# A hybrid attention layer on eight cores: scores of both kv heads as 64-row matmul pairs, one product for the meta keys, last norms dealt to three engines

**Profile.** How to read it: one execution, slowest core, us unless ns; L and a number is a source line. 1 busy time by engine, 2 the same in 40 slices (tenths; PEclk the granted TensorE clock), 3 DMA queues, 4 the chain that set the end, 5 groups by cost and what they waited for, 6 DMA issues and landing times.

```text
span 1511.3 us, 26898 instructions; the slowest of 8 cores (1504.6 to 1511.3 us)
## 1 busy us (share of the span) xinstructions
PE 1459.6 (97%) x9002; PEld 762.7 (50%) x9002; DVE 992.6 (66%) x1799; ACT 559.6 (37%) x1050; POOL 232.5 (15%) x242
## 2 busy tenths in 40 slices
PE   4979999989999999999999999999999999999997
PEld 2545554446444565446544464554644455454443
DVE  6676567656676767668676776767767676762735
ACT  4376433352333433334343443335233343331110
POOL 4121112210011101112011211111101110110101
PEclk9989999999999999999999999999999999999999
DMA  9983999966433563345533464344633454334643
GB/s 176 241 223 87 186 218 204 200 216 215 142 101 123 169 221 101 109 140 180 197 113 107 131 213 165 98 126 155 231 118 112 124 168 163 105 100 151 200 163 111
DMA packets 65568, 238.14 MB, mean 158 GB/s; under 512 B 7550, under 2 KB 7806, under 8 KB 65304
## 3 DMA queue, kind: packets, MB, share of 16 engines
q1 hardware_dynamic: 55068, 198.65, 41.1%
q0 software_dynamic: 10368, 37.79, 12.4%
HBM read 220.71 MB, written 38.80 MB: 172 GB/s over the span
## 4 chain that ended last, share of the span: by engine, by line
PE 88%; DMA 4%; DVE 3%; issue 2%; ACT 1%; POOL 1%; SPq 0%; DVEq 0%; POOLq 0%; ACTq 0%
PE PB L618 61%; PE PB L857 17%; DMA wd_s<-WS 2%; PE PB L648 1%; PE PB L689 1%; PE PB L807 1%; PE PB L809 1%; POOL LNS L566 1%; DMA WS<-w_fd 1%; PE PB L813 1%; DVE LNS L1052 1%; PE PB L828 1%; PE PB L831 1%; PE PB L830 1%; PE PB L783 0%
## 5 line engine op out<-in xcount | busy, mean ns | idle before, releaser
L618 PE MATMUL PB<-HT,WS 128*128 128x512 bf16 x3216 | 730.9, 379 | 6.1 <-DMA WS<-wi_s 5.3
L618 PEld LDWEIGHTS PB<-HT,WS 128*128 128x128 bf16 x3216 | 305.9, 98 | 359.4 <-issue 24.9
L857 PE MATMUL PB<-WS,AT 128*128 128x512 bf16 x1328 | 297.3, 379 | 0.2 <-DVE AT L1285 0.2
L566 POOL TENSOR_TENSOR LNS<-LNS,C 128x1 f32<-128x1 f32 (+1 forms) x97 | 140.3, 1447 | 981.3 <-DVE LNS L1056 978.5
L1040 ACT ACTIVATE SGF<-PB 128x512 f32<-128x512 f32 x176 | 105.2, 597 | 357.0 <-PE PB L618 351.5
L1277 DVE SCALAR_TENSOR_TENSOR SGF<-SGF,PB 128x512 f32<-128x512 f32 x176 | 120.6, 685 | 161.8 <-ACT SGF L1040 160.8
L857 PEld LDWEIGHTS PB<-WS,AT 128*128 128x128 bf16 x1328 | 126.8, 98 | 145.3 <-issue 3.8
L1285 DVE SCALAR_TENSOR_TENSOR AT<-SGF,PB 128x512 bf16<-128x512 f32 x176 | 120.2, 683 | 45.5 <-PE PB L618 41.9
L1069 DVE SCALAR_TENSOR_TENSOR TOK<-TOK,LNS,LNC 128x1024 f32<-128x1024 f32 x95 | 121.5, 1280 | 22.8 <-POOL LNS L566 22.7
L916 ACT ACTIVATE HT<-PB 128x1024 bf16<-128x1024 bf16 x64 | 64.9, 1025 | 162.2 <-PE PB L648 162.0
L1059 DVE SCALAR_TENSOR_TENSOR TOK<-TOK,LNS,LNC 128x1024 f32<-128x1024 f32 x96 | 122.5, 1276 | 0.0
(11 more groups left out here) (151 smaller groups left out, 1382.5 us busy)
## 6 DMA issues: line engine op xcount, KB each, us to landing
WS<-gu_s SPq DMA_DIRECT2D x154, 512.0 KB, 4.0
WS<-wd_s SPq DMA_DIRECT2D x77, 512.0 KB, 3.9
WS<-wi_s SPq DMA_DIRECT2D x57, 512.0 KB, 4.2
TOK<-x SPq DMA_DIRECT2D x32, 512.0 KB, 7.3
out<-TOK POOLq DMA_DIRECT2D x28, 512.0 KB, 5.2
WS<-w_gu POOLq DMA_DIRECT2D x16, 512.0 KB, 10.0
gu_s<-WS SPq DMA_DIRECT2D x16, 512.0 KB, 10.5
WS<-w_fd POOLq DMA_DIRECT2D x11, 512.0 KB, 11.1
```

Source lines behind the costliest of these rows:

```text
L566: pool.tensor_tensor(out=L[:, 14:15], in0=L[:, 14:15], in1=C32[0:L.shape[0], C_NH:C_NH + 1], op=ALU.pow).then_inc(g_rs, 1)
L618: ins = pe.matmul(o, lhsT=l, rhs=r, start=(idx == 0), stop=(idx == n - 1))
L857: ins = pe.matmul(PB[own + j][:, :], lhsT=AT[:, fc, j * 128:(j + 1) * 128], rhs=W[:, w0:w0 + 512], start=(fc == 0), stop=(fc == NFC - 1))
```

**Old kernel.**

| what | before |
|---|---|
| median time | 1512.84 us (1512.2 and 1513.48) |
| profiled execution, its own time | 1512.86 us |
| its span on the slowest core (all cores 1504.6 to 1511.3) | 1511.3 us |
| mean granted TensorE clock of the cores | 0.992 to 0.996 of full |
| TensorE busy | 1459.6 us, 97% |
| VectorE / ScalarE / GpSimd busy | 992.6 / 559.6 / 232.5 us (66 / 37 / 15%) |
| score matmuls, 128 rows, 512 columns (L807, L809) | 126 |
| meta score matmuls (L813) | 64 |
| matmuls with the values, 65 columns (L828, L830, L831) | 760 |
| exponentials of scores on ScalarE, 512 columns (L1026, L1029) | 126, mean 594 and 598 ns |
| exponentials of meta scores (L1035) | 64, mean 579 ns |
| copies of the queries to SBUF, 64 partitions (L987) | 64, mean 681 ns |
| largest single wait of TensorE | 4.7 us; the groups of waits by line add up to about 45 us |

**Task.**

```python
s_band = jnp.einsum('bnikgd,bnjkd->bkgnij', qb, kband).astype(jnp.float32) * scale
s_meta = jnp.einsum('bnikgd,bmkd->bkgnim', qb, km).astype(jnp.float32) * scale
...
s_band = jnp.where(valid, s_band - sl * dist_band.astype(jnp.float32), NEG_INF)
s_meta = s_meta - sl * dist_meta.astype(jnp.float32)
p = sink_softmax(jnp.concatenate([s_meta, s_band], axis=-1), sink[None, :, :, None, None, None])
...
o_real = (jnp.einsum('bkgnim,bmkd->bnikgd', p[..., :N_META], vm)
          + jnp.einsum('bkgnij,bnjkd->bnikgd', p[..., N_META:], vband))
```

**Modification.**

- The features of kv head 0 lie on partitions 0 to 63 and those of kv head 1 on partitions 64 to 127, of queries (`QST`) and keys (`KST`) alike; the weights' columns are reordered on the host for it. Each score matmul reads 64 rows, and those of the two kv heads stand next to each other in the list. One `sc` step makes all four score matmuls of a tile and takes all four shared banks.
- The ALiBi term leaves the matmul: it becomes the per-partition bias of the exponential, another one for each query head, so each exponential over 512 columns becomes four over 128.
- The meta scores of all 8 heads become one product (`mt`): four matmuls of 128 columns accumulate into 128 partitions (8 heads by 16 keys), one exponential of 128 columns follows. In `pv` one matmul of 260 columns stands for the four meta matmuls of 65 columns. The sink is added on VectorE.
- The steps of a tile stand in another order around these.
- In the last block, the last tile's down projection is split into two times 256 columns in two banks, its statistics are taken in three parts, the final scaling of tiles 0 and 1 goes to ScalarE and their final addition to GpSimd, and each tile's `m2` comes after the next tile's `n2`.
- The zero fills and table loads of the additional rows are gone; in the first block, `sc` uses banks 4 to 7 and `pv` the shared ones.

```diff
     c["c16"] = c16.astype(bf)
     slopes = 2.0 ** (-8.0 * (np.arange(8) + 1) / 8.0)
     a = np.arange(128)
-    tile = np.arange(TB) // 128
-    qrows = np.zeros((4, 8, TB), np.float32)
-    for h in range(8):
-        qrows[0, h, :] = slopes[h]
-        qrows[1, h, :] = -slopes[h] * np.tile(a, TB // 128)
-        qrows[2, h, :] = 128.0 * slopes[h]
-        qrows[3, h, :] = -128.0 * slopes[h] * (tile + 1)
-    c["qrows"] = qrows.astype(bf)
-    kb = np.ones((4, 2, 640), np.float32)
-    kb[0, :, :] = np.tile(a, 5)[None, :]
-    kb[2, :, :] = (np.arange(640) // 128)[None, :]
-    c["kbrows"] = kb.astype(bf)
-    km = np.ones((4, 32, 2, 16), np.float32)
-    km[0] = (np.arange(16) - 16.0)[None, None, :]
-    km[2] = (1.0 - 4.0 * (np.arange(32) // 4))[:, None, None]
-    c["kmrows"] = km.astype(bf)
+    c["ab"] = np.concatenate([slopes * (a[:, None] - 64.0), slopes * (a[:, None] - 192.0)], axis=1)
+    c["ind"] = np.repeat(np.eye(8), 16, axis=0)
+    dist = 128.0 * np.arange(32)[None, None, :] + 80.0 - np.arange(16)[None, :, None]
+    c["mb"] = (-slopes[:, None, None] * dist).reshape(128, 32)
     return c
...
-    s = [("sc", b, 2 * j), half]
+    s = [("sc", b, j), half, ("mt", b, j)]
     s += [("m1", b, j - 2)] if j > 1 else []
-    s += [half, ("mk", b, 2 * j), ("kt", b, j), ("am", b, j), half]
+    s += [half, ("kt", b, j), ("am", b, j), ("mk", b, 2 * j), half]
     s += [("ot", b, j - 1)] if j > 0 else []
-    s += [half, ("pv", b, 2 * j), half]
+    s += [half, ("o", b, j), ("pv", b, 2 * j), half]
     s += [("op", b, j - 1), ("n1", b, j - 1)] if j > 0 else []
-    s += [("sc", b, 2 * j + 1), half, ("mk", b, 2 * j + 1), ("o", b, j), half]
-    s += [("og", b, j), half] + ([("pv", b, 2 * j + 1), half] if j < 3 else [half, ("pv", b, 2 * j + 1)])
+    s += [half, ("mk", b, 2 * j + 1), half, ("og", b, j), ("pv", b, 2 * j + 1), half, half]
     return s
...
-        k = NBANK.get(kind, 0) - (i % 2 if kind == "sc" else 0)
-        if b == 0 and kind in ("sc", "pv", "op"):
-            banks[step] = {"sc": [4, 5, 6][:3 - i % 2], "pv": [7], "op": [4 + 2 * (i % 2), 5 + 2 * (i % 2)]}[kind]
+        k = NBANK.get(kind, 0)
+        if b == 0 and kind in ("sc", "op"):
+            banks[step] = {"sc": [4, 5, 6, 7], "op": [4 + 2 * (i % 2), 5 + 2 * (i % 2)]}[kind]
             continue
...
+        QST = sb("QST", [128, 4, TB], BF16)
+        KST = sb("KST", [128, 640], BF16)
...
-        KMT = sb("KMT", [128, NT, 2, 16], BF16)
-        VM = sb("VM", [128, 2, 65], BF16)
+        KMZ = sb("KMZ", [128, 4, 144], BF16)
+        VMZ = sb("VMZ", [128, 8, 65], BF16)
+        VMT = sb("VMT", [128, 2, 64], F32)
...
-        PTM = sb("PTM", [128, 2, TB], BF16)
+        PTM = sb("PTM", [128, 2, 128], BF16)
+        DEN = sb("DEN", [128, 2, 4], F32)
...
+                elif kind == "m2" and i < 2:
+                    t = TOK[tok(b, i)]
+                    on.wait_ge(a_set, 8 + i)
+                    pool.tensor_tensor(out=t[:], in0=t[:], in1=LNC[:, 5, :], op=ALU.add).then_inc(g_fin, 1)
...
@@ -509,7 +493,7 @@
                     s = tok(b, i)
                     dst = out[T * 128:(T + 1) * 128, :]
                     if i < 3:
-                        on.wait_ge(d_lo, lnn[("n2", b, i)] + 1)
+                        on.wait_ge(*((g_fin, i + 1) if i < 2 else (d_lo, lnn[("n2", b, i)] - 1)))
                         sp.dma_start(out=dst, in_=TOK[s][:]).then_inc(m_end, 16)
                     else:
...
                 elif kind == "sc":
-                    n, j, k = 8 * b + i, i // 2, i % 2
-                    t = 4 * b + j
-                    qv = QST[:, 4 * k:4 * k + 4, j * 128:(j + 1) * 128]
-                    n0 = 2 * n - min(n, 2)
-                    on.wait_ge(m_aug, 48)
-                    on.wait_ge(a_q, 8 * b + 8)
-                    on.wait_ge(a_k, 2 * b + 2)
+                    t, nt = T, 1 if T == 0 else 2
+                    n0 = max(4 * t - 2, 0)
+                    on.wait_ge(a_q, 4 * b + 4)
+                    on.wait_ge(a_k, b + 1)
+                    for m in range(nt):
+                        for k in range(2):
+                            rows = slice(64 * k, 64 * k + 64)
+                            o = bank(bk[2 * m + k], a_pt, n0 + nt * k + m + 1)
+                            pe.matmul(o[:, :], lhsT=KST[rows, 128 * (i + 1 - m):128 * (i + 2 - m)], rhs=QST[rows, :, tc], start=True,
+                                      stop=True).then_inc(p_sc, 1)
+                elif kind == "mt":
+                    on.wait_ge(a_q, 4 * b + 4)
                     on.wait_ge(a_meta, A_META["km"])
-                    own = bank(bk[0], a_pt, n0 + 1)
-                    prev = bank(bk[1], a_pt, n0 + 2) if t > 0 else None
-                    pe.matmul(own[:, :], lhsT=KST[:, k, 128 + 128 * j:256 + 128 * j], rhs=qv, start=True, stop=True).then_inc(p_sc, 1)
-                    if t > 0:
-                        pe.matmul(prev[:, :], lhsT=KST[:, k, 128 * j:128 + 128 * j], rhs=qv, start=True, stop=True).then_inc(p_sc, 1)
-                    if k == 0:
-                        met = bank(bk[2], a_ptm, n + 2)
-                        for h in range(2):
-                            ins = pe.matmul(met[32 * h:32 * h + 32, :], lhsT=KMF[:, 32 * t + 16 * h:32 * t + 16 * h + 32],
-                                            rhs=QST[:, 4 * h:4 * h + 4, j * 128:(j + 1) * 128], start=True, stop=True)
-                        ins.then_inc(p_sc, 1)
+                    o = bank(bk[0], a_ptm, T + 1)
+                    mm_group(o[:, 0:128], [(KMF[:, 128 * g:128 * g + 128], QST[:, g, tc]) for g in range(4)]).then_inc(p_mt, 1)
                 elif kind == "pv":
                     n, j, k = 8 * b + i, i // 2, i % 2
                     t = 4 * b + j
-                    n0 = 2 * n - min(n, 2)
                     on.wait_ge(d_pt, n + 1)
-                    on.wait_ge(a_ptm, n + 1)
+                    on.wait_ge(a_ptm, t + 1)
                     on.wait_ge(d_vs, b + 1)
                     on.wait_ge(d_meta, D_META["vs"])
                     on.wait_ge(d_set, NDSET)
                     pb = bank(bk[0], d_ost, n + 1)
+                    pe.matmul(pb[:, 0:260], lhsT=PTM[:, t % 2, :], rhs=VMZ[:, 4 * k:4 * k + 4, :], start=True, stop=False)
                     for g in range(4):
                         o, gc = pb[:, g * 65:(g + 1) * 65], slice(g * 128, (g + 1) * 128)
-                        pe.matmul(o, lhsT=PT[k][:, 0, gc], rhs=VS[:, j + 1, k, :], start=True, stop=False)
                         if t > 0:
                             pe.matmul(o, lhsT=PT[k][:, 1, gc], rhs=VS[:, j, k, :], start=False, stop=False)
-                        ins = pe.matmul(o, lhsT=PTM[:, k, gc], rhs=VM[:, k, :], start=False, stop=True)
+                        ins = pe.matmul(o, lhsT=PT[k][:, 0, gc], rhs=VS[:, j + 1, k, :], start=False, stop=(g == 3))
                     ins.then_inc(p_pv, 1)
...
@@ -854,19 +834,27 @@
                             w0 = (i % 2) * 1024 + sub * 512
                             if fc == 0:
                                 bank(own + j, d_hr, 8 * b + 4 * hf + j + 1)
-                            ins = pe.matmul(PB[own + j][:, :], lhsT=AT[:, fc, j * 128:(j + 1) * 128], rhs=W[:, w0:w0 + 512],
+                            n = 256 if own == 0 and j == 3 else 512
+                            ins = pe.matmul(PB[own + j][:, 0:n], lhsT=AT[:, fc, j * 128:(j + 1) * 128], rhs=W[:, w0:w0 + n],
                                             start=(fc == 0), stop=(fc == NFC - 1))
+                            if n == 256:
+                                if fc == 0:
+                                    bank(4, d_hr, 8 * b + 9)
+                                ins = pe.matmul(PB[4][:, 0:n], lhsT=AT[:, fc, j * 128:(j + 1) * 128], rhs=W[:, w0 + n:w0 + 2 * n],
+                                                start=(fc == 0), stop=False)
                         if s == 10 and j < 3:
                             ins.then_inc(p_dj, 1)
                     ins.then_inc(p_dn, 1)
                 elif kind == "dt":
-                    for m in range(12, 22):
-                        W = weights(("dn", b, m))
-                        for sub in range(2):
-                            fc = 2 * (m - 11) + sub
-                            w0 = (m % 2) * 1024 + sub * 512
-                            ins = pe.matmul(PB[i][:, :], lhsT=AT[:, fc, tc], rhs=W[:, w0:w0 + 512], start=False, stop=(fc == NFC - 1))
-                    ins.then_inc(p_dt, 1)
+                    for k, c0, n in ((i, 0, 512),) if i < 3 else ((3, 0, 256), (4, 256, 256)):
+                        for m in range(12, 22):
+                            W = weights(("dn", b, m))
+                            for sub in range(2):
+                                fc = 2 * (m - 11) + sub
+                                w0 = (m % 2) * 1024 + sub * 512 + c0
+                                ins = pe.matmul(PB[k][:, 0:n], lhsT=AT[:, fc, tc], rhs=W[:, w0:w0 + n], start=False,
```

(150 more changed lines are left out.)

117 lines of the change are left out of this document (51 added, 66 removed).

**Estimate beforehand.** TensorE, busy for 97% of the span, was taken to bound the kernel. From 1512.8 us, 13.5 less for matmuls, 3 more for waiting and 1 less for the last norms and first block gave 1501 us, range 1492 to 1513.

**Effect.** Slower: a run takes 4.0% more time than it did.

The changed kernel takes 1574.05 us (median) beside 1514.11 us for the kernel before in the same runs: ratio 1.0396, 95% interval 1.0383 to 1.041. It is 4% slower. 1501 us, and a range from 1492 to 1513, had been forecast. Each kernel has a slower state in some executions, whatever the kernel, and fast executions alone are compared here.

A forecast was written before the change was run, and what follows sets the result against it.

The forecast's parts named there:

- The sum of the matmuls: TensorE, each tile's scores, meta keys and products with the values: 2.00 us falls to 1.58, 13.5 us less over 32 tiles.
- ScalarE's burst of sixteen exponentials: After one score step, 16 exponentials of 128 columns last 4.5 us, not 2.4; 0.1 us of waiting a tile, 3 in all.
- The stated way to the slower side: 64-row pairs run one after the other, saving nothing on scores; exponentials hold TensorE 0.3 us a tile: about 1522 us.
- All four shared banks in one step: All four shared banks hang on ScalarE's exponentials; transposes behind the second half step come about 4.5 us after the scores.
- The first block: At the kernel's start: a gain of perhaps as much as the last norms' 0.5 us.
- the norms dealt to three engines: At the kernel's end: the dealt-out last norms hide part of the last 8 us, about 0.5 us gained.

**Why the prediction was wrong.**

**The main cause: a mask behind a norm, with too little matmul work between.** The kernel got slower by 60 us because, in each tile that also has an output projection to finish, VectorE's mask of the second kv head was left behind two additions and a layer norm in its list, while the new order of steps gave TensorE only two half steps (two times 8 matmuls of SwiGLU, 3.45 us) of work between the output projection and the product that needs the mask. The mask was ready 8.8 us behind the start of the projection, before as after; TensorE came to the product 9.7 us behind it before, and could have come 6.9 us behind it after. Each time TensorE stood still for about 2 us: 43.1 us in 21 waits behind the first of the eight blocks of tokens. Moving that one mask ahead of the additions, with nothing else changed, took the kernel from 1574.05 to 1533.97 us. Putting the new order of these steps alone into the kernel before made it 1580.2 us, with 21 such waits there. Both directions show it.

The parts add up. Behind the first block the profiled core takes 54.0 us more. The 21 waits are 46.5 us of it from start to start (2.2 us each), the lower clock about 14, the short waits for banks and copies about 4; the cheaper matmuls take off about 9 (7 blocks of 1.3 us) and the shorter end 1.5. That is 54 us, as far as estimates of this kind go.

**The half-rate clock that the waits bring.** With the idle time went a lower granted clock: 0.979 on the slowest core, where it was 0.993, so 33.1 us of full-rate work lost (1575.7 x 0.021) against 10.6. About 17 us of this lie behind the first block (33.1 less 155.1 x 0.10), where it had been 3.4 (10.6 less 144.7 x 0.05). After one wait that ended at 421.7 us the windows of the trace of the changed kernel (length, TensorE busy, granted clock, DMA) read:

```profile
423.00:425.00 2.00, 2.00 (x7) 0.50 0.04 8
425.00:427.00 2.00, 2.00 (x10) 0.86 0.00 0
```

TensorE had been idle for 2 us; then its clock was at the lower level, 1.2 GHz, for somewhat over 3 us, and 16 matmuls took 5.2 us instead of 3.5. Not every wait does this: 7 of the 21 did on this core (3 to 7 on the eight cores), and the one at 609.96 us was followed by matmuls at full rate. With the mask moved and the waits gone, the granted clock behind the first block was 1.00 again, as before the change, where the changed kernel has 0.99. The page "TensorE: Matmul & The Clock Gate" of the Trainium skill, part "What's actually happening", says that the clock depends on how busy the engine has been. The trace agrees for those 7, with 0.50 in the stretch after the wait; why the others had none is not shown.

**The sum of the matmuls was nearly right.** It said 1.58 us for a tile's scores, meta keys and products with the values, down from 2.00. The trace has 0.63 us for the two score pairs with the way to 64 rows and back, 0.22 for the meta product and two times 0.35: 1.55 us. The two 64-row matmuls of a pair run together: four of 512 columns take 0.54 us, where four in full height take 0.86. The Trainium skill's page "TensorE: Matmul & The Clock Gate" says in "Part 3: Packing small matmuls" that matmuls in different row groups overlap, and the trace agrees. In a whole later block at the full clock, the changed kernel needs 177.7 us beside its waits and the kernel before 179.0: 1.3 us less, where four tiles of 0.42 us, 1.7 us, were forecast. With the new order of steps in both, the new computation is 13.4 us shorter behind the first block, but about 4 us of that are clock and 1.5 us the end of the kernel. So the gain was there, some 9 us over the seven later blocks, and was given back several times over.

**The step that failed: where waits come from.** The prediction looked for new waits in one place, ScalarE's burst of sixteen exponentials, and put them at 0.1 us a tile, 3 us in all. In their place came waits for VectorE's mask, 43.1 us as stated behind the first block, and about 14 us of lower clock behind that block with them, for which the sum had no term. The burst's length was nearly right (4.25 us, 4.5 forecast), and it does no harm in the later blocks' waits for the mask: with one wide exponential for four, 2.42 us a tile, the 21 waits stayed at 43.1 us and the kernel took 1564.79 us. It never asked what stands ahead of the mask on VectorE. The numbers were in the trace of the kernel before: additions and norm (L1272 twice, L1051, L1052, L1054, L1059) are 0.69 + 0.69 + 0.69 + 0.68 + 0.21 + 1.27 us, the first addition starts when the first half of the output projection is done, and a SwiGLU step (0.68) and the mask (0.68) follow. From the end of that first half VectorE needs 7.1 us to finish the mask (751.24 to 758.34), and two half steps plus the projection's second half are 5.2 us of matmuls. The difference, 1.9 us, is what TensorE then waited in each such tile (2.02 us). The stated way to the slower side (pairs one after the other, the burst holding TensorE, 1522 us) was the wrong mechanism as well, and 52 us short of the measured time.

**All four shared banks in one step.** The prediction named this, but saw only the exponentials as those who hold the banks. With the mask moved, the fourth score matmul of a tile waited for the read of the product just ahead: it started 0.89 us after the first, not 0.23. Doing that product half a step sooner as well took another 6.6 us off (1527.41 us). In the changed kernel itself this wait does not show. Even with both moves a later block takes 179.3 us, beside 179.0 before the change: new short waits (for the mask, and for the copy of the last projection) take up what the matmuls save, and the kernel is 13.6 us behind the one before, most of it in the first block.

**The first block.** Forecast as a gain of perhaps 0.5 us, it became 10.4 us longer (the copy that opens the next block's work starts at 155.10 instead of 144.68 us). Its granted clock is 0.90, where it was 0.95, about 8 us of it, and its waits are longer; which of them bring the lower clock was not worked out. The four exponentials for one are 3.8 us of this: with one wide exponential the copy came at 151.34 us, and TensorE's waits for the meta keys' exponential, which stands behind the burst on ScalarE, fell from 5.2 to 0.7 us. Giving two products of the first tile their old banks, with the mask moved, shifted the copy by 0.7 us and the time not at all. With the new order of the later blocks alone in the kernel before it came at 144.3 us, so that order has no part in it. The first block has a list of its own, which the change rewrote too and no run varied; the rest was not settled between it and the other shared banks.

**The end.** A gain of 0.5 us was forecast for the norms dealt to three engines. TensorE's last matmuls, before and then after:

```profile
1483.77 17.64 PE L868 MATMUL PB<-WS,AT 128*128 128x512 bf16 x80
```

```profile
1549.77 17.48 PE L855 MATMUL PB<-WS,AT 128*128 128x512 bf16 x100
```

From their end to the end of the kernel it takes 8.4 us (1567.25 to 1575.7), where it took 9.9 (1501.41 to 1511.3): a gain of 1.5 us, read from the two traces and not from a run of its own. The last tile's timeline shows what still delays it:

```profile
1569.05 1.46 POOL L547 TENSOR_TENSOR LNS<-LNS,C 128x1 f32<-128x1 f32 x1
1570.02 1.28 DVE L1067 SCALAR_TENSOR_TENSOR TOK<-TOK,LNS,LNC 128x1024 f32<-128x1024 f32 x1
1571.21 1.41 DVE L1112 SCALAR_TENSOR_TENSOR TOK<-TOK,LNS,LNC 128x512 f32<-128x512 f32 x2
```

GpSimd has the last tile's scale ready at 1570.51, but VectorE is still busy with the tile before it until 1571.3. So 0.8 us of what the smaller last pieces win is given back by the step put between.

**What to carry to other kernels.**

Where engines run through static lists, cost each consumer's wait from the producer's whole list: what stands ahead of the producer on its own engine, from which event on, against the matmul work that stands between. Here a mask of 0.7 us, left behind a norm when the matmul work ahead of its product shrank by 2.8 us, cost 40 us, more than four times the 9 us or so that the cheaper matmuls saved. When matmuls get cheaper or are merged, count again the matmul work that stands between a producer and its consumer (here between the output projection and the product), and ask who holds each bank that a merged step now needs at once.

**What the runs showed of the hardware.**

- ScalarE's exponential over 128 columns with a per-partition bias shows 424 ns on average as its own duration, but sixteen in a row start 250 ns apart (the first at 590.39 us, the instruction behind them at 594.39). The Trainium skill's page "ScalarE: Activation LUTs", section "What ACT_TABLE_LOAD costs", gives a fixed part and a part per column, and an overlap of instructions in a row; from it one would estimate 387 ns alone and 294 ns in a row. The distance in the trace decides: 250 ns.
- Going from full-height matmuls to 64-row pairs and back cost about 0.2 us: the pairs' four matmuls and the way there and back take 0.63 us, where two full-height matmuls take 0.43.
- A single idle gap of 2 us in TensorE's otherwise full stream was followed by somewhat over 3 us at the lower clock in 7 of 21 cases on the profiled core (0.50 from 423 to 425 us) and by none in the others. With the new order alone in the kernel before it was 11 of 21 (9 to 11 on the eight cores).
- A gap costs more than the wait that the profile states: 2.02 us of stated wait were 2.18 us from start to start, since the last matmul ahead of it counts as busy until its modelled end.
